# Dots of gathered rows in a two-layer decoder: VectorE multiplies pairs, ScalarE sums rows

## The edit

The dot instruction is replaced by a plain multiply of two gathered rows by x, in place in the ring, and ScalarE then reads each row of products with a summing activation, which frees the slot. The eight-dot buffer and its copy go. In block 1 the three parts of the one-hot work of block 0 are written out in a new order: `weigh(l, 0)` comes after the first batch of block 1, the compares one batch later, the subtractions two batches behind the gathers. `pick` and `pickf` move to another address.

```diff
...
     VG = D // 2
     VB = (D - VG) // P
     SPREAD = 8
+    BEHIND = 2
+    PAIR = 2
     assert P // SPREAD == TB
     STEPS = 16
     WQ_SLOT = [CH * (QKV[l] + 4) for l in range(DEPTH)]
...
         onehot = at("onehot", 160 * K, [P, 2, 2, SPREAD, P])
         vring = at("vring", 176 * K, [P, VRING, VG])
         vblk = at("vblk", 144 * K, [P, VRING, D - VG])
-        pick = at("pick", 192 * K, [P, 2, PICKS], U32)
-        pickf = at("pickf", 193 * K, [P, 2, PICKS])
+        pick = at("pick", 80 * K, [P, 2, PICKS], U32)
+        pickf = at("pickf", 81 * K, [P, 2, PICKS])
 
         gb2 = at("gb2", 160 * K, [P, 2, D])
         vout = at("vout", 64 * K, [P, VB, T * P])
...
                 early(range(EARLY * (len(STREAM[l]) - EARLY_FROM[l]), UB * RING))
                 for n, (j, t) in enumerate(UNITS[1:], 1):
                     unit_routed(n)
-                    with pool.Fori(0, UB // 2) as it:
-                        for half in range(2):
-                            gather_u(t, 2 * TOPK * j + half * RING, b0 + n * UB + half, half, it, 2)
-                            if t:
-                                b = j * UB + half
-                                if j == 0 and half == 0:
-
-                                    pool.wait_ge(pickT_moved, T * l + 1)
-                                key_distances(b * SPREAD, half, T * TB * l + b, it, 2)
+                    for u in range(UB):
+                        gather_u(t, 2 * TOPK * j + u * RING, b0 + n * UB + u, u % 2)
+                        b = j * UB + u
+                        if t and b == BEHIND:
+
+                            pool.wait_ge(pickT_moved, T * l + 1)
+                            key_distances(0, 0, T * TB * l, 0, 0)
+                        if t and b >= BEHIND:
+                            g = b - BEHIND + 1
+                            key_distances(g * SPREAD, g % 2, T * TB * l + g, 0, 0)
+                key_distances((TB - 1) * SPREAD, (TB - 1) % 2, T * TB * l + TB - 1, 0, 0)
                 with pool.Fori(0, TB // 4) as it:
                     for half in range(2):
                         gather_v(l, 0, half, it, spreads=True)
...
                 a.wait_ge(gate_sub, ROUTES * l + PH // 2 * (t + 1) + 1)
                 a.activation(gate[:, t, :], gate[:, t, :], ACT.Exp).then_inc(gate_exp, 1)
 
-            def move_spread(l, t):
+            def sum_dots(l, rows):
+
+                for row in rows:
+                    t, col = divmod(row, PICKS)
+                    if row % PAIR == 0:
+                        a.wait_ge(dots_mult, (l * JOBS + row) // PAIR + 1)
+                    products = ring[:, row % RING, :]
+                    a.activation(products, products, ACT.Identity, accum_out=act[:, t, col:col + 1]
+                                 ).then_inc(slot_free, 1)
+
+            def gelus(l, t):
+
+                a.wait_ge(slot_free, RING + l * JOBS + (t + 1) * PICKS)
+                a.activation(act[:, t, :], act[:, t, :], ACT.Gelu).then_inc(gelu_done, 1)
+
+            def move_picks(l, t):
 
                 a.wait_ge(pickT_done, T * l + t + 1)
                 a.copy(pickT[:], ps[:, 4, 0:3 * P].rearrange("p (k n) -> p k n", n=P)).then_inc(pickT_moved, 1)
+
+            def spreading(l, t):
+
                 g0 = TB * (T * l + t)
 
                 def weigh_hot(buf, b, it):
...
                     j = i - WQ_SLOT[l]
                     if j > 0 and j % CH == 0:
                         route_scores(l, j // CH - 1)
+                    n = i - EARLY_FROM[l] - 1
+                    if n >= 0:
+                        sum_dots(l, range(EARLY * n, EARLY * (n + 1)))
                 for g in finished(l, len(STREAM[l])):
                     move_group(l, g)
                 route_scores(l, PH // 2 - 1)
+                sum_dots(l, range(EARLY * (len(STREAM[l]) - EARLY_FROM[l] - 1), 3 * UB * RING))
                 gates(l, 0)
-                for t in range(T):
-
-                    a.wait_ge(dots_kept, l * BATCHES + (t + 1) * TB + 1)
-                    a.activation(act[:, t, :], act[:, t, :], ACT.Gelu).then_inc(gelu_done, 1)
-                    move_spread(l, t)
+                sum_dots(l, range(3 * UB * RING, 4 * UB * RING))
+                gelus(l, 0)
+                weigh_hot, move_batch = spreading(l, 0)
+                for b in range(TB):
+                    sum_dots(l, range(PICKS + b * RING, PICKS + (b + 1) * RING))
+                    if b == 0:
+                        move_picks(l, 0)
+                        continue
+                    if b == 1:
+                        weigh_hot(0, 0, 0)
+                    weigh_hot(b % 2, b, 0)
+                    move_batch(b - 1, 0)
+                    if b == TB - 2:
+                        gates(l, 1)
+                move_batch(TB - 1, 0)
+                gelus(l, 1)
+                move_picks(l, 1)
+                weigh_hot, move_batch = spreading(l, 1)
+                weigh_hot(0, 0, 0)
+                with a.Fori(0, TB // 2 - 1) as it:
+                    weigh_hot(1, 1, it)
+                    move_batch(0, it)
+                    weigh_hot(0, 2, it)
+                    move_batch(1, it)
+                weigh_hot(1, TB - 1, 0)
+                move_batch(TB - 2, 0)
+                move_batch(TB - 1, 0)
 
                 a.wait_ge(spread_done, 2 * T * TB * (l + 1) + 4)
                 gain_shift(a, gb2, ln2_g, ln2_b, l)
...
 
 
                 pe.wait_ge(picks_ready, T * l + t + 1)
+
+                pe.wait_ge(spread_moved, 2 * TB * (T * l + t) + 2)
                 for n, rows in enumerate((pickf[:, 0, :], pickf[:, 1, :], act[:, t, :])):
                     last = pe.transpose(ps[:, 4, n * P:(n + 1) * P], rows, ident[:])
                 last.then_inc(pickT_done, 1)
...
 
                 v.wait_ge(routed, ROUTES * l + n + 1 + (n > 0 or h0 + H == 2))
 
-            def dot_batch(t, col, batch, it=0, stride=0):
-
-
-                v.wait_ge(dots_kept, it * stride + batch + 1)
-                for r in range(RING):
-                    v.wait_ge(rows_in[r], it * (16 * stride) + 16 * (batch + 1))
-                    v.tensor_tensor_reduce(ring[:, r, :], ring[:, r, :], xt[:, t, :], 1.0, 0.0, ALU.mult, ALU.add,
-                                           act8[:, r:r + 1]).then_inc(slot_free, 1)
-
-                v.wait_ge(slot_free, it * (stride * RING) + (batch + 2) * RING)
-                v.tensor_copy(act[:, t, bass.ds(it * (stride * RING) + col, RING)], act8[:]).then_inc(dots_kept, 1)
+            def dot_batch(t, batch):
+
+                for r in range(0, RING, PAIR):
+                    for one_ in range(r, r + PAIR):
+                        v.wait_ge(rows_in[one_], 16 * (batch + 1))
+                    rows = ring[:, r:r + PAIR, :]
+                    v.tensor_tensor(rows, rows, xt[:, t, :].unsqueeze(1).broadcast_to([P, PAIR, D]), ALU.mult
+                                    ).then_inc(dots_mult, 1)
 
             def weigh(l, t):
 
...
                     ln_finished(v, 2 * T * l + m)
 
                 for b in range(UB):
-                    dot_batch(0, b * RING, b0 + b)
+                    dot_batch(0, b0 + b)
                     if b == 0:
                         route(l, 1)
                 route(l, 2)
 
 
                 for n, (j, t) in enumerate(UNITS[1:], 1):
-                    with v.Fori(0, UB // 2) as it:
-                        for half in range(2):
-                            dot_batch(t, 2 * TOPK * j + half * RING, b0 + n * UB + half, it, 2)
-                            if t:
-                                b = j * UB + half
-                                one_hots(l, 0, b * SPREAD, half, T * TB * l + b, it, 2)
-                    if j == PH // 2 - 1:
-                        weigh(l, t)
+                    for u in range(UB):
+                        dot_batch(t, b0 + n * UB + u)
+                        b = j * UB + u
+                        if t and b == 0:
+                            weigh(l, 0)
+                        elif t:
+                            if b == 1:
+                                one_hots(l, 0, 0, 0, T * TB * l, 0, 0)
+                            one_hots(l, 0, b * SPREAD, b % 2, T * TB * l + b, 0, 0)
+                    if t and j == PH // 2 - 1:
+                        weigh(l, 1)
                     if n + 2 < len(UNITS):
                         route(l, n + 2)
 
```

More of the change, by code:

```diff
@@ L233, in decoder_trunk @@
         gate = small("gate", [P, T, PICKS])
-        act8 = small("act8", [P, RING])
         act = small("act", [P, T, PICKS])
@@ L308, in decoder_trunk @@
         vout_turned = sem("vout_turned")
-        dots_kept = sem("dots_kept")
+        dots_mult = sem("dots_mult")
         gelu_done = sem("gelu_done")
@@ L688, in move_batch @@
                                ps[:, 4 + half, :].rearrange("p (q k) -> p k q", q=4)).then_inc(spread_moved, 1)
[L691 to L702, removed]
+                return weigh_hot, move_batch
             a.sem_inc(spread_moved, 2)
```

(3 more changed lines are left out.)

## The program it belongs to

```python
q = (xc @ w_q).reshape(T, P_HEADS, 2, P_HALF)
sc = jnp.einsum('thcd,hckd->thck', q, subkeys)
s_top, i_top = lax.top_k(sc, P_TOPK)
...
best, pos = lax.top_k(cand, P_TOPK)
experts = jnp.take_along_axis(cand_idx, pos, axis=-1)
g = jax.nn.softmax(best, axis=-1).reshape(T, P_HEADS * P_TOPK)
e = experts.reshape(T, P_HEADS * P_TOPK)
ue = u[e]
ve = v[e]
act = jax.nn.gelu(jnp.einsum('ted,td->te', ue, xc), approximate=False)
h = (g * act).astype(x.dtype)
return jnp.einsum('te,ted->td', h, ve)
```

## Where the time went without the edit

| | before |
|---|---|
| time, median of three (lowest to highest) | 3854.72 us (3852.94 to 3859.82) |
| span of the profiled execution | 3846.8 us |
| busy: VectorE / GpSimd / TensorE / ScalarE | 2837.2 / 2279.1 / 2096.5 / 792.6 us |
| line 1254, the dots, 512 of them | 1220.6 us, mean 2.44 us |
| line 445, issues of u gathers, 512 of them | 934.5 us, mean 1.83 us; landing 9.1 us after issue (median) |
| a cast on ScalarE of 128x2048 (line 551) | mean 1.90 us |
| share of line 1254 in the chain of waits | 24.2% |
| 600 to 700 us: VectorE busy, DMA share, GB/s | 97.35 us, 0.94, 377 |
| 1000 to 1100 us: the same | 97.91 us, 0.85, 336 |

### Profiler output for the unedited kernel

One profiled execution on the slowest core, in us unless ns is written; L12 is line 12 of the kernel. 1 busy time (PEld: TensorE's weight loads), 2 busy tenths in 40 slices (PEclk: granted clock), 3 DMA queues, 4 the chain that ended last, 5 costly groups with the idle time before them and its releaser, 6 DMA issues.

```text
span 3846.8 us, 38112 instructions
## 1 busy us (share of the span) xinstructions
PE 2096.5 (54%) x11260; PEld 1873.1 (49%) x11260; DVE 2837.2 (74%) x4002; ACT 792.6 (21%) x1413; POOL 2279.1 (59%) x1378
## 2 busy tenths in 40 slices
PE   7767740001112489998888878620001112499996
PEld 7656740001111478887777767520001112488885
DVE  2664699999998855566355553999999997856556
ACT  3433210002223610000344433200011224600000
POOL 4335777777787743443644446777777787633444
PEclk9888875555555689999899988765555555699998
DMA  5224689998898799999443433889988897799997
GB/s 187 84 85 134 255 310 364 377 366 336 336 360 310 260 338 363 365 380 341 164 130 123 132 121 132 306 314 372 380 356 333 336 365 278 257 363 364 370 365 269
DMA packets 258340, 1094.69 MB, mean 285 GB/s; under 512 B 23616, under 2 KB 24256, under 8 KB 191168
## 3 DMA queue, kind: packets, MB, share of 16 engines
q0 software_dynamic: 147456, 805.37, 54.4%
q1 hardware_dynamic: 108768, 283.14, 21.1%
q10 hardware_dynamic: 2016, 4.93, 0.4%
HBM read 1090.73 MB, written 2.10 MB: 284 GB/s over the span
## 4 chain that ended last, share of the span: by engine, by line
DVE 44%; DMA 22%; issue 12%; PE 11%; POOL 6%; ACT 4%; DVEq 1%; POOLq 0%; ACTq 0%; SPq 0%
DVE ring L1254 24%; DMA vring<-in_peer_v_dram,idxs 19%; PE ps L804 3%; PE ps L805 3%; PE ps L806 3%; ACT w_hi L551 2%; DVE ps L1305 2%; POOL w_lo L422 2%; POOL ring L445 2%; DMA ring<-in_peer_u_dram,idxs 2%; DVE rd L1132 1%; DVE rd L1138 1%; ACT prob L622 1%; POOL vring L474 1%; DVE topi L1196 1%
## 5 line engine op out<-in xcount | busy, mean ns | idle before, releaser
L1254 DVE CUSTOM_DVE_ANT_0 ring<-ring,xt 128x2048 f32<-128x2048 f32 x512 | 1220.6, 2442 | 24.3 <-DMA ring<-in_peer_u_dram,idxs 15.0
L445 POOL DMA_INDIRECT ring<-in_peer_u_dram,idxs x512 | 934.5, 1825 | 358.9 <-DVE act L1254 177.7
L975 PE MATMUL ps<-spread,vblk 128*128 (+1 forms) x4096 | 886.6, 380 | 1.6 <-ACT spread L687 1.3
L474 POOL DMA_INDIRECT vring<-in_peer_v_dram,idxs x512 | 493.5, 964 | 617.8 <-DVE ps L1305 517.2
L422 POOL TENSOR_TENSOR w_lo<-raw,w_hi 128x1536 fp32r<-128x1536 f32 (+1 forms) x132 | 543.1, 4115 | 506.8 <-ACT w_hi L551 489.2
L975 PEld LDWEIGHTS ps<-spread,vblk 128*128 128x128 f32 x4096 | 779.2, 190 | 108.8 <-ACT spread L687 1.9
L1302 DVE SCALAR_TENSOR_TENSOR ps<-vring,act,ps 128x512 f32<-128x512 f32 x512 | 386.3, 754 | 436.1 <-DMA vring<-in_peer_v_dram,idxs 432.1
L960 PE MATMUL ps<-onehot 128*128 128x128 f32 x1024 | 236.9, 425 | 828.7 <-ACT spread L687 734.9
L960 PEld LDWEIGHTS ps<-onehot 128*128 128x128 f32 x1024 | 221.6, 328 | 844.4 <-issue 844.4
L804 PE MATMUL ps<-xT_hi,w_hi 128*128 128x256 f32 x1312 | 405.0, 309 | 126.5 <-POOL w_lo L422 107.4
L1052 DVE TENSOR_TENSOR w_lo<-raw,w_hi 128x512 fp32r<-128x512 f32 x108 | 104.6, 969 | 393.7 <-ACT w_hi L551 393.5
(11 more groups left out here) (156 smaller groups left out, 2619.6 us busy)
## 6 DMA issues: line engine op xcount, KB each, us to landing
vblk<-in_peer_v_dram SPq DMA_DIRECT2D x256, 512.0 KB, 6.7
raw<-in_b_w_qkv_dram SPq DMA_DIRECT2D x48, 1024.0 KB, 5.2
raw<-in_peer_w_q_dram SPq DMA_DIRECT2D x32, 1024.0 KB, 5.2
raw<-in_a_w_qkv_dram SPq DMA_DIRECT2D x20, 1024.0 KB, 5.1
raw<-in_a_w_o_dram SPq DMA_DIRECT2D x16, 1024.0 KB, 5.1
raw<-in_b_w_o_dram SPq DMA_DIRECT2D x16, 1024.0 KB, 5.1
ring<-in_peer_u_dram,idxs POOLq DMA_INDIRECT x512, 9.1
vring<-in_peer_v_dram,idxs POOLq DMA_INDIRECT x512, 6.8
```

The source lines that it names most:

```text
L445: pool.indirect_dma_start(out=ring[:, r, :], out_offset=None, in_=peer_u.rearrange("l e d -> (l e) d"), in_offset=bass.IndirectOffsetOnAxi ...
L474: pool.indirect_dma_start(out=vring[:, r % VRING, :], out_offset=None, in_=peer_v.rearrange("l e (h d) -> (l e h) d", d=VG), in_offset=bas ...
L975: last = pe.matmul(ps[:, c // 2, (c % 2) * T * P:(c % 2 + 1) * T * P], vblk[:, r, c * P:(c + 1) * P], spread[:, :, at_, :], start=first an ...
L1254: v.tensor_tensor_reduce(ring[:, r, :], ring[:, r, :], xt[:, t, :], 1.0, 0.0, ALU.mult, ALU.add, act8[:, r:r + 1]).then_inc(slot_free, 1)
```

## On the chip

Slower: a run takes 9.2% more time than it did.

The changed kernel takes 4212.91 us (median of four, 4190.81 to 4224.74), the kernel before 3856.33 us beside it: ratio 1.0922, 95% interval 1.089 to 1.0955. That is 357 us slower; the forecast was 4030 us, with a range up to 4160 us. The profiled execution has a span of 4207.8 us. One single execution stands apart in all that was measured for this document: of ten of the kernel with its dots back on VectorE (the last experiment) one took 8020.73 us, the others 3834 to 3854 us, and it is in no ratio.

The account below looks back on a forecast made before the run. VectorE was taken to set the pace in the gather-and-dot stage, with GpSimd's gathers held up. Three first-block and four second-block units in each of two layers add about 200 us, less 30 us: +175 us, 4030 us, range 3830 to 4160 us.

Parts of the forecast that it names:

- No time saved on VectorE by the multiply: Gather-and-dot stage: a pair multiply of 4096 elements takes an estimated 4.4 us, or 2.2 us a row, as now.
- One gather issue passes per VectorE instruction: Gather-and-dot stage: a 4.4 us pair lets one gather through where two rows are used up; 16 per 32-row unit.
- A unit of block 0 grows by 10 to 15 us: First block: some 10 more gathers in VectorE's idle time at 1.25 us each, 12 us, plus a few for late rows.
- A unit of block 1 grows by 15 to 20 us: Second block: shut-out gathers, and slots also freed behind ScalarE's one-hot work, add 15 to 20 us a unit.
- Some 30 us come back from the copy of eight dots: Dot stage: the copy of eight dots with its waits goes, about 0.45 us in each of 64 batches, 30 us.
- The way to the other side: GpSimd gets through inside long multiplies or waits, nothing starves; copies, waits, stretched dots go: about 3820 us; faster 0.2.
- The range: Whole kernel: 3830 to 4160 us around the predicted 4030 us; slower had chance 0.75.

Follow-up runs that it names:

- the last experiment: Against the changed kernel: one-hot work in its new order kept, each dot again one multiply-and-sum on VectorE freeing its slot, no eight-dot copy; 3847.66 us, ratio 0.9984.

## Afterwards

### Why the prediction was right in direction and too small in size

The main cause of the 357 us is the length of the multiply: VectorE's 4.4 us instruction over two rows holds up GpSimd's issue of the next gather until it ends. With the one instruction of 128x4096 written as two of 128x2048, and every wait kept, the kernel took 4016 us instead of 4213 us (197 us back). The rest is mostly the place of ScalarE's one-hot work ahead of its sums (79 us more back with it one batch later) and the pair as such (53 us more back row by row). What failed in the forecast are its two terms for what a unit grows by, both too small.

- *No time saved on VectorE by the multiply.* The forecast said 4.4 us a pair, as much as two dots. Measured 4.43 us by itself and 4.67 us as the mean over the run, against 2.29 and 2.44 us for a dot. Right.
- *One gather issue passes per VectorE instruction.* The forecast read this from gathers of 1.90 us beside dots of 2.29 us, and from one that it put 0.9 us after the end of a one-hot compare (by the rows it is 0.8 us). Measured: gathers of 4.7 us beside multiplies of 4.43 us. Right, and shown by the split into two multiplies, where gathers took 1.9 us again. With ScalarE's sums left out and the slots freed by the multiply, a unit of block 0 still took 107.9 us, against 108.7 us with them: late frees aren't behind it. By the Trainium skill, "SBUF — State Buffer", section "Who interferes with whom", a VectorE instruction with two SBUF inputs contends with a GpSimd instruction that reads SBUF. The trace agrees: the gather has its indices in SBUF, and took 0.94 us alone and 4.7 us beside the multiply. The same section reports of a probe that `tensor_tensor` did not stall a DMA; here a `tensor_tensor` held up the issue of an indirect DMA, and the measurement decides.
- *A unit of block 0 grows by 10 to 15 us.* This term was mis-sized. The forecast took 12 us of idle time for the gathers that find no multiply's end, and "a few more because rows then land late". In the changed kernel VectorE waited 19.6 and 22.6 us for rows in the second and third unit, and units grew by 16 to 21 us. The shut-out gathers were sized about right: two short multiplies took the third unit from 108.7 to 96.8 us, 11.9 us less. What the forecast put at nothing is the wait for both rows of a pair, and that ScalarE gets the first row only with the second: with both gone, on top of short multiplies and later one-hot work, the unit went from 95.4 to 89.0 us, VectorE's wait in it from 8.1 to 1.7 us, and the kernel got 53 us faster. It also counted three such units a layer; the rest of the first unit lost 19 to 20 us in each layer too.
- *A unit of block 1 grows by 15 to 20 us.* Also too small: 21 to 29 us. The forecast added ScalarE's busy time to about 22 us a batch (measured 80.1 us in four batches), and saw no ring of waits. ScalarE's one-hot work for batch b waited for a GpSimd subtraction that comes after the gathers of batch b+1, and the sums that free the slots stood behind it; ScalarE stood still 36.4 us in a unit of 122 us. With that work one batch later the kernel took 4142 us alone (71 us back), and with short multiplies as well 3937 us (276 us back). The long multiply weighs on block 1 too: with ScalarE's sums left out the same unit still took 114.7 us, against 121.6 us in the changed kernel and 99.7 us before.
- *Some 30 us come back from the copy of eight dots.* With the dots on VectorE, no copies and the new one-hot order the kernel was at 0.9984 of before (interval 0.9969 to 1.0): about 4 us, hardly to be told from nothing. The third unit did get 2.6 us shorter; the last two units of each layer together got 9 to 12 us longer.
- *The way to the other side,* GpSimd getting through inside a long multiply or in the waits (3820 us), did not come about: gathers passed in the waits, but each such wait was VectorE starving.
- *The range.* Its upper end, 4160 us, lies some 305 us over the kernel before. The dots alone grew by 336 us in the two layers, where the forecast had 200 us.

All together, two short multiplies, later one-hot work and rows one by one leave the split at 3884 us, 33 us or 0.8% over before. No run isolates this rest. It is not the third unit (89.0 us, 89.2 before). What is left of the first unit after its first batch is 8 to 10 us longer in each layer, and so are the last two units together; these are as much longer (9 to 12 us) with the new order and VectorE's dots, the first unit isn't.

### What to carry to other kernels

Where GpSimd issues the transfers that feed VectorE, the length of VectorE's instructions can be part of the transfer rate. Here joining two multiplies saved next to nothing (4.43 us for two rows, 2.29 us for one) and took a gather's issue from 1.9 us to as much as 4.7 us. It goes for instructions like these, multiplies and compares of two tensors: beside VectorE's searches for maxima an issue took 0.94 us. Before work is handed to a second engine, look at what stands ahead of it in that engine's queue, and whether that waits on the engine which the handed-over work is to free. When a loop over single items is made one over pairs, the wait for the second item is a cost of its own.

### What the runs showed of the hardware that wasn't expected

- The summing activation of 128x2048 took 1.90 us, plus 0.19 us for the read of the sum that overlaps the next one: two rows took 3.9 us (701.78 to 705.68 us in the changed kernel), less than the pair's multiply of 4.4 us, so ScalarE was the faster of the two in block 0: over the second unit it waited 41.3 us for multiplies.
- The plain multiply of 128x2048 takes as long as the multiply-and-sum: 2.287 against 2.286 us. The latter's read of the sum, 0.08 us, overlaps the next dot (both start at 668.75 us before the change). Without its sum the dot is no cheaper on VectorE.
- A GpSimd copy of eight indices took 4.40 us beside a long multiply and 0.19 us without one: small GpSimd work is held up as well as a gather. It works the other way too: the multiply in which GpSimd's subtraction of 1.90 us ran took 6.49 us instead of 4.43 us.
